# Hybrid attention and retention block: head sums in PSUM, packed constants, later tile chain, one score buffer and five projection banks in short iterations

## What was changed

1. In `ev` the scaling writes `O` in place, and the diagonal products accumulate on it; `ea` then makes one copy, one scaling and one sum instead of a sum over 260 columns, a scaling and a sum, also where there are no off-diagonal steps.
2. Six constants become two transfers, queued behind two loads of x, and the forget column of the weights gets a packed copy.
3. The chain for the next tile's norm (`xl`, `xs`, `xm`, `xn`) comes 14 us later after every fourth tile.
4. The first keys of a new sequence wait for the first two scores of the last head that reads them and not for all; in `order` the scores ahead of them shrink accordingly, and `cum` no longer waits for the end of all products. The order of the pieces at this place changes.
5. In iterations q = 0, 1, 2 ("wide") the scores use only buffer 0, and its other two banks join the projections' rotation, five instead of three; the scores of these iterations also come singly and no longer in pairs (`group`).

The rest of the diff renames semaphores and counters accordingly. The core of it:

```diff
+            more = LAG["x3"] if g % 4 == 3 else 0.0
             if g + 5 < nseq * nt:
-                at(e + LAG["xs"], "xs", g + 5)
-                at(e + LAG["xm"], "xm", g + 5)
-                at(e + LAG["xn"], "xn", g + 5)
+                at(e + more + LAG["xs"], "xs", g + 5)
+                at(e + more + LAG["xm"], "xm", g + 5)
+                at(e + more + LAG["xn"], "xn", g + 5)
             if g + 6 < nseq * nt:
-                at(e + LAG["xl"], "xl", g + 6)
+                at(e + more + LAG["xl"], "xl", g + 6)
...
         if gi % nqs == 0 and gi > 0:
-            b = [("ff", gi), ("fk", gi, 0), ("fk", gi, 1), ("fk", gi, 2), ("fq", gi, 0), ("fq", gi, 1),
-                 ("fq", gi, 2), ("fk", gi, 3), ("cum", gi), ("fq", gi, 3), ("fv", 4 * gi), ("fv", 4 * gi + 1), ("fv", 4 * gi + 2),
-                 ("fv", 4 * gi + 3)]
+            b = [("ff", gi), ("fk", gi, 0), ("fk", gi, 1), ("fq", gi, 0), ("fq", gi, 1), ("fq", gi, 2), ("fk", gi, 2),
+                 ("fk", gi, 3), ("cum", gi), ("fv", 4 * gi), ("fv", 4 * gi + 1), ("fv", 4 * gi + 2), ("fv", 4 * gi + 3),
+                 ("fq", gi, 3)]
...
-        group = 2 if gi is not None and gi % nqs <= 3 else 1
+        group = 2 if gi is not None and gi % nqs == 3 else 1
...
             if f[0] == "fk" and gi is not None and j == 0 and f[1] % nqs == 0:
-                while steps and steps[0] <= last[(gi, min(7, 2 * f[2] + 2))]:
+                while steps and steps[0] <= first[(gi, min(7, 2 * f[2] + 2))] + 1:
                     acc += cost_exp[STEPS[steps[0]][2]]
                     sc(steps.pop(0))
             if f not in gens:
                 gens[f] = unit(f[0], *f[1:], parts=cost_of.get(f[0], (4, 0.43))[0], cost=c)
-            if f[0] == "cum" and f[1] % nqs == 0:
-                while pend:
+            if f[0] == "cum" and f[1] % nqs == 0 and gi is not None:
+                while steps and steps[0] <= first[(gi, 7)] + 1:
+                    acc += cost_exp[STEPS[steps[0]][2]]
+                    sc(steps.pop(0))
+                while pend and pend[0][0] <= first[(gi, 7)] + 1:
                     pv()
             piece = PIECE_OF.get(f[0])
...
-    at(0.005, "c0")
+    at(0.015, "c0")
...
+def wide(it, nseq, nqs):
+
+    return 0 <= it < nseq * nqs and it % nqs <= 2
+
+
+def iteration(s):
+
+    if s[0] in ("ff", "cum", "fk", "fq"):
+        return s[1] - 1
+    if s[0] == "fv":
+        return s[1] // 4 - 1
+    if s[0] == "o":
+        return s[1] // 4 + 1
+    return s[1] // 4
+
...
     USE = {}
+    COUNT = [0] * 5
+    SC_BUF, SC_PREV = [], []
+    SC_FIRST = {}
+    PB_FIRST = {}
+    turn = -1
+    stale = [False, False]
+    seen = [0, 0]
     for s in ORDER:
-        if s[0] in ("ff", "fk", "fq", "fv", "fz", "rk", "rq", "rv", "rz", "o") and s[-1] == 0:
-            USE[s[:-1]] = len(USE)
-        elif s[0] in ("cum", "rs", "ro", "rkv"):
-            USE[s[:-1]] = len(USE)
+        if s[0] == "sc":
+            n = s[1]
+            SC_BUF.append(0 if wide(STEPS[n][0], NSEQ, NQS) else n % 2)
+            SC_PREV.append(seen[SC_BUF[n]])
+            seen[SC_BUF[n]] = n + 1
+            if SC_BUF[n] == 1:
+                if False in stale:
+                    PB_FIRST[n] = (COUNT[3], COUNT[4])
+                stale = [True, True]
+        first_part = s[0] in ("cum", "rs", "ro", "rkv") or s[-1] == 0
+        if s[0] in ("ff", "fk", "fq", "fv", "fz", "rk", "rq", "rv", "rz", "o", "cum", "rs", "ro", "rkv") and first_part:
+            n_bank = 5 if wide(iteration(s), NSEQ, NQS) else 3
+            turn = turn + 1 if turn + 1 < n_bank else 0
+            key = s[:-1]
+            USE[key] = (turn, COUNT[turn])
+            COUNT[turn] += 1
+            if turn >= 3 and stale[turn - 3]:
+                SC_FIRST[key] = seen[1]
+                stale[turn - 3] = False
...
         def bank(*use):
-            return pb[USE[use] % 3]
+            k = USE[use][0]
+            return pb[k][:, :] if k < 3 else sc[1][:, 512 * (k - 3):512 * (k - 2)]
 
         def full(e, *use):
-            e.wait_ge(pb_full[USE[use] % 3], USE[use] // 3 + 1)
+            e.wait_ge(pb_full[USE[use][0]], USE[use][1] + 1)
 
         def freed(e, *use):
-            e.wait_ge(pb_free[USE[use] % 3], USE[use] // 3 + 1)
+            e.wait_ge(pb_free[USE[use][0]], USE[use][1] + 1)
 
         def take(e, *use):
-            if USE[use] >= 3:
-                e.wait_ge(pb_free[USE[use] % 3], USE[use] // 3)
+            k, before = USE[use]
+            if before > 0:
+                e.wait_ge(pb_free[k], before)
+            if SC_FIRST.get(use, 0) > 0:
+                e.wait_ge(expd, SC_FIRST[use])
 
...
+        def first_scores_of(e, gi, h):
+
+            e.wait_ge(scd, 2 * (FIRST[(gi, h)] + 2))
+
...
-                    e.dma_start(out=g1t[:, :], in_=g1t_d[:, :]).then_inc(c_g1, 16)
-                    e.dma_start(out=eye[:, :], in_=eye_d[:, :]).then_inc(c_eye, 16)
-                    e.dma_start(out=fbt[:, :], in_=bass.AP(tensor=fb_d.tensor, offset=0, ap=[[0, 128], [1, FOX_HEADS]])).then_inc(c_const, 16)
-                    e.dma_start(out=triu[:, :], in_=triu_d[:, :]).then_inc(c_const, 16)
-                    e.dma_start(out=tri[:, :], in_=tri_d[:, :]).then_inc(c_const, 16)
-                    e.dma_start(out=small[:, :], in_=small_d[:, :]).then_inc(c_const, 16)
+                    e.dma_start(out=pair[:, :], in_=pair_d[:, :]).then_inc(c_pair, 16)
+                    e.dma_start(out=pack[:, :], in_=pack_d[:, :]).then_inc(c_pack, 16)
...
-                    if n >= 2:
-                        e.wait_ge(expd, n - 1)
+                    if SC_PREV[n] > 0:
+                        e.wait_ge(expd, SC_PREV[n])
+                    if n in PB_FIRST:
+                        for m in range(2):
+                            if PB_FIRST[n][m] > 0:
+                                e.wait_ge(pb_free[3 + m], PB_FIRST[n][m])
...
-                    e.matmul(sc[n % 2][:, lo:512], lhsT=K[re:re + 64, 0, p, k, :], rhs=QS[re:re + 64, p, lo:512],
+                    e.matmul(sc[SC_BUF[n]][:, lo:512], lhsT=K[re:re + 64, 0, p, k, :], rhs=QS[re:re + 64, p, lo:512],
                              start=True, stop=True).then_inc(scd, 1)
-                    e.matmul(sc[n % 2][:, 512 + lo:1024], lhsT=K[ro:ro + 64, 1, po, k, :], rhs=QSW[ro:ro + 64, p % 2, lo:512],
+                    e.matmul(sc[SC_BUF[n]][:, 512 + lo:1024], lhsT=K[ro:ro + 64, 1, po, k, :], rhs=QSW[ro:ro + 64, p % 2, lo:512],
                              start=True, stop=True).then_inc(scd, 1)
...
-                    begin = k == 0 or kind == "d0"
-                    if begin:
-                        if kind == "d0" and gi % NQS > 0:
-                            e.wait_ge(evd, sum(8 for m in range(gi) if m % NQS > 0) + h + 1)
-                        elif 8 * gi + h > 0:
-                            e.wait_ge(addd, 8 * gi + h)
+                    begin = n == FIRST[(gi, h)]
+                    if begin and 8 * gi + h > 0:
+                        e.wait_ge(oud, 8 * gi + h)
+                    if kind == "d0" and not begin:
+                        e.wait_ge(evd, sum(8 for m in range(gi) if m % NQS > 0) + h + 1)
...
-                        src = bass.AP(tensor=win_d.tensor, offset=SRC["ff"], ap=[[D_IN, 128], [128 * D_IN, 8], [1, 8]])
-                        e.dma_start(out=slot(j, 64).rearrange("p (a b) -> p a b", a=8), in_=src).then_inc(c_w[j % N_SLOT], 16)
+                        e.dma_start(out=slot(j, 64), in_=wff_d[:, :]).then_inc(c_w[j % N_SLOT], 16)
...
-                        e.wait_ge(pvd, LAST[(gi - 1, 7)] + 1)
+                        e.wait_ge(pvd, FIRST[(gi - 1, 7)] + 2)
                     if gi > 1:
-                        e.wait_ge(addd, 8 * (gi - 1))
+                        e.wait_ge(oud, 8 * (gi - 1))
...
-                        scores_of(e, gi - 1, min(7, 2 * p + 2))
+                        first_scores_of(e, gi - 1, min(7, 2 * p + 2))
...
                 elif s[0] == "ev":
                     gi, h = s[1], s[2]
-                    q = gi % NQS
-                    e.wait_ge(pvd, FIRST[(gi, h)] + 2 * q)
+                    e.wait_ge(pvd, FIRST[(gi, h)] + 2 * (gi % NQS))
                     e.wait_ge(wd, 6 * (gi + 1))
-                    if 8 * gi + h > 1:
-                        e.wait_ge(epd, 8 * gi + h - 1)
-                    e.tensor_scalar(out=OO[:, h % 2, :, :].rearrange("p a b -> p (a b)"), in0=O[:, 0:260],
-                                    scalar1=Fx[:, gi % 2, h:h + 1], scalar2=None, op0=ALU.mult).then_inc(evd, 1)
+                    e.tensor_scalar(out=O[:, 0:260], in0=O[:, 0:260], scalar1=Fx[:, gi % 2, h:h + 1], scalar2=None,
+                                    op0=ALU.mult).then_inc(evd, 1)
                 elif s[0] == "ea":
                     gi, h = s[1], s[2]
                     n = 8 * gi + h
-                    e.wait_ge(pvd, LAST[(gi, h)] + 1)
                     o = OO[:, h % 2, :, :].rearrange("p a b -> p (a b)")
```

(96 more changed lines are left out.)

39 lines of the change are left out of this document (18 added, 21 removed).

## The program it belongs to

```python
u = rms_norm(h, pre_norm_gain)                          # (B, S, 1024), S = 4096
proj = jnp.einsum('bsd,de->bse', u, w_in)               # 4104 columns
fq, fk, fv, fz, ff, rq, rk, rv, rz = jnp.split(proj, split_points, axis=-1)
# forgetting attention, 8 heads of 64, causal
c = cumsum(log_sigmoid(ff + bias)); logits = q.k/8 + c[t] - c[s]
fox = softmax(logits) @ v * silu(fz)
# retention, 4 heads of 128, with rotary q and k, decayed state, group norm
ret = group_norm(retention(rq, rk, rv)) * silu(rz)
out = concatenate([fox, ret]) @ w_out
h = h + rms_norm(out, post_norm_gain)
```

## The kernel as it stood

| What | Value |
|---|---|
| median of 3 runs | 2299.66 us (2298.91 to 2299.97) |
| the profiled execution | 2295.2 us, span of its slowest core 2293.7 us |
| DVE, ACT, POOL busy | 1241.6, 1497.2, 600.8 us |
| DMA share, 0 to 120 us | 0.95 |
| ACT busy, 120 to 450 and 1160 to 1450 us | 153.48 of 330, 128.47 of 290 us |
| PE's waits for DVE on mm (L1067), the same stretches | 15.2 and 10.0 us |
| PE's waits for DVE on gret (L1053), the same | 4.8 and 4.1 us |

### Its profile

The page is one execution under the profiler, slowest core; times in us unless marked ns, Lnnn a source line. Parts: engine busy times, 40 slices in busy tenths (PEclk is TensorE's granted clock), DMA queues, the critical chain, the costliest instruction groups (busy, mean ns, idle before and its releaser), DMA issues.

```text
span 2293.7 us, 56996 instructions; the slowest of 8 cores (2277.1 to 2293.7 us)
## 1 busy us (share of the span) xinstructions
PE 1995.6 (87%) x17970; PEld 984.3 (43%) x18240; DVE 1241.6 (54%) x3242; ACT 1497.2 (65%) x1958; POOL 600.8 (26%) x839
## 2 busy tenths in 40 slices
PE   3478798989989999999897889899898999999997
PEld 2134353545444444444453434344544444344343
DVE  2473757475654645535416575756556474463444
ACT  1133355666777878879862345566677787887995
POOL 0032414141321402303203242423223041230121
PEclk9789999999999999999979999999999999999998
DMA  8942424242422313313214342424233231320211
GB/s 196 213 102 70 113 64 120 54 117 57 97 75 72 82 43 82 88 22 90 75 15 100 83 108 76 121 63 108 67 90 90 49 94 48 82 71 24 63 41 76
DMA packets 249648, 189.24 MB, mean 83 GB/s; under 512 B 202896, under 2 KB 219408, under 8 KB 249360
## 3 DMA queue, kind: packets, MB, share of 16 engines
q1 hardware_dynamic: 242560, 164.56, 28.0%
q10 hardware_dynamic: 6800, 21.01, 4.3%
HBM read 95.34 MB, written 33.55 MB: 56 GB/s over the span
## 4 chain that ended last, share of the span: by engine, by line
PE 62%; DVE 11%; issue 10%; DMA 7%; ACT 6%; POOL 2%; SPq 1%; DVEq 1%; ACTq 0%; POOLq 0%
PE pb L653 30%; PE O L814 12%; PE sc L787 12%; PE pb L720 5%; ACT PT L938 4%; DMA VA<-w_in 2%; DMA RT<-rot 2%; DVE mm L1067 1%; DVE OO L1152 1%; DVE OO L1154 1%; DVE mixed L1184 1%; DMA y<-xd 1%; DMA uT<-xn 1%; DMA xd<-x 1%; DVE OO L1165 1%
## 5 line engine op out<-in xcount | busy, mean ns | idle before, releaser
L938 ACT ACTIVATE PT<-sc,B 128x1024 bf16<-128x1024 f32 x896 | 974.2, 1114 | 271.0 <-PE O L814 143.2
L653 PE MATMUL pb<-W,uT 128*128 128x512 bf16 x2892 | 768.1, 386 | 76.7 <-DVE mm L1067 34.0
L814 PE MATMUL O<-VA,PT 128*128 128x65 bf16 x8448 | 439.7, 196 | 79.4 <-DVE PT L1134 35.3
L814 PEld LDWEIGHTS O<-VA,PT 128*128 128x128 bf16 x8448 | 336.5, 99 | 318.3 <-issue 278.0
L787 PE MATMUL sc<-QS,K 64*128 64x512 bf16 (+1 forms) x1152 | 410.7, 379 | 41.5 <-ACT PT L938 37.0
L789 PE MATMUL sc<-QSW,K 64*128 64x512 bf16 (+1 forms) x1152 | 412.8, 381 | 0.0
L1208 POOL TENSOR_TENSOR rot<-mm 128x256 bf16<-128x256 f32 x128 | 93.5, 731 | 1189.5 <-DVE mm L1067 1189.5
L653 PEld LDWEIGHTS pb<-W,uT 128*128 128x128 bf16 x3072 | 256.6, 99 | 333.1 <-issue 137.4
L653 PE MATMUL pb<-WO,mixT 128*128 128x512 bf16 x964 | 254.1, 382 | 9.2 <-DVE mm L1067 5.2
L787 PEld LDWEIGHTS sc<-QS,K 64*128 64x128 bf16 x1152 | 95.5, 93 | 376.0 <-issue 366.6
L941 ACT ACTIVATE PT<-sc 128x1024 bf16<-128x1024 f32 x128 | 131.0, 1023 | 119.9 <-PE sc L789 98.3
(11 more groups left out here) (104 smaller groups left out, 2159.2 us busy)
## 6 DMA issues: line engine op xcount, KB each, us to landing
x_s<-x SPq DMA_DIRECT2D x62, 512.0 KB, 3.6
xd<-x SPq DMA_DIRECT2D x62, 512.0 KB, 3.5
y<-xd SPq DMA_DIRECT2D x61, 512.0 KB, 2.7
VA<-w_in ACTq DMA_DIRECT2D x32, 512.0 KB, 14.3
QSW<-QS SPq DMA_DIRECT2D x128, 64.0 KB, 2.0
cst<-cossin SPq DMA_DIRECT2D x64, 96.0 KB, 2.0
VA<-w_out ACTq DMA_DIRECT2D x8, 512.0 KB, 14.4
gfox<-x SPq DMA_DIRECT2D x4, 512.0 KB, 7.7
```

What stands on the lines that cost most here:

```text
L653: ins = e.matmul(out, lhsT=lhsT(kc), rhs=rhs(kc), start=(kc == 0), stop=(kc == 7))
L814: ins = e.matmul(O[:, c0:c0 + 65], lhsT=PT[:, n % 2, b * 512 + t * 128:b * 512 + (t + 1) * 128], rhs=VA[:, 2 * k + b, h, :], start=(begin ...
L938: e.activation(out=PT[:, n % 2, :], in_=sc[n % 2][:, :], func=AF.Exp, scale=0.125, bias=B[:, k, h:h + 1]).then_inc(expd, 1)
```

## On the chip

The kernel now needs 3.2% less time.

The changed kernel takes 2226.26 us (median of 4 runs) beside 2299.28 us of the kernel before on the same chip: ratio 0.968, 95% interval 0.9663 to 0.9697, so 73 us or 3.2% faster, below the forecast range of 2248 to 2296 us. Some executions of any of these kernels fall in a second, slower state (here one of the four, 2423 us), and the ratios are of the fast ones alone.

A forecast was written before the change was run, and what follows sets the result against it. PE was taken to bound the kernel, busy 1995.6 of 2293.7 us. Gains of 17 + 6 + 6 + 3 = 32 us were to bring 2299.7 to 2268 us, range 2248 to 2296.

The forecast's parts named there:

- banks: Wide iterations, first three of each sequence: two more projection banks win half of 34.1 us of bank waits, 17 us.
- boundary: Between the two sequences, 1145 to 1159 us: earlier keys and cum fill PE while ACT runs exponentials, 6 us won.
- head sums: End of each head: a shorter copy replaces the 260-column sum; of 19.1 us of waits, with less DVE work, 6 us.
- start: Kernel start: DMA is 0.95 busy for 120 us on weights, so packed constants win little, 3 us.
- Only idle time can be won: Whole kernel: PE's idle time is what the change can win, PE being busy 1995.6 of 2293.7 us.
- The later tile chain: Norm chain for the next tile, after every fourth tile: its 14 us delay counts as nothing.
- The rival: Wide iterations: one score buffer stops PE 0.3 us on each of 192 steps, 58 us, giving 2326 us; slower 0.09.

## Review

### Why the prediction missed: right direction, wrong places

The prediction was faster by 32 us, to 2268 us, in four terms: banks 17, boundary 6, head sums 6, start 3. Measured was 73 us, to 2226 us, outside its range. The main cause of the outcome is the chain of three DVE operations at the end of each head: with the old sums alone put back the kernel took 2266 us, 40 of the 73 us.

**Head sums, 6 us: the mis-sized term.** The next head may write its products only after the last of the three operations, since that product bank is single. The prediction took the wait of PE that the profile names for it, 19.1 us in all, as what could be won, and compared durations (428 ns against 283); that the copy needn't be awaited it saw, but gave it no price. What counted is the time from the first of the three operations to the next head's products. Of 1.43 us it became 0.96 us: the scaling and the copy read and write different columns, so nothing makes the copy wait, and DVE starts it 0.33 us after the start of a 0.41 us operation. With the same three operations made to wait for each other, and no work added, the kernel took 2264 us, 38 us more. So less work on DVE and the freer early scaling are left with about the 2 us between 2264 and 2266. The named wait showed 14.2 us in the changed kernel and 33.6 in the serial one, a difference of 19 for a cost of 38: of the rest, 11 us were waits under other names and 7.5 us were slower matmuls (2007.3 beside 1999.8 us busy, granted clock 0.975 beside 0.978). The named total was no cap on what could be won.

The Trainium skill, page "VectorE: DVE Perf Modes", section "The DRAIN you can't avoid", tells of a chain of copies whose time was the same with a semaphore after each as with one at the end, and the page draws "Minimize op *count*, not sems" in its rules for kernel authors. Here the measurement differs and decides: with the same count, but each operation waiting for the one just ahead, the starts were 0.515 + 0.398 us apart instead of 0.329 + 0.200. The page's section "Two Vector instructions with no wait between them" and its remark that an operation that is not held starts earlier agree with the trace's 0.33 us behind a 0.41 us operation.

**Only idle time can be won: not so.** The prediction began from PE's idle time as all that the change can win. On the cores whose traces hold every matmul, PE's idle time fell from 276.4 to 223.6 us and its busy time from 2010.7 to 1996.5 us (medians), with the granted clock up from 0.967 to 0.981: 14 us came from the same matmuls taking less time.

**Banks, 17 us: wrong.** The step was that half of 34 us of waits for a projection bank would be won, and that single scores into one buffer cost nothing. With the old three banks, two score buffers and paired scores put back the kernel took 2226.7 us, the same. The waits on the bank did go (18.5 us in the short iterations, q = 0 to 2, of the second sequence). Part came back at once, as DVE, busy for over 60% of those stretches, was late for the next thing too: PE's waits for the mask rose from 11.2 to 19.2 us. In all six short iterations PE's idle time was still 13 us less than with three banks. But its busy time was 9 us more, and there the prediction had a term at nothing: 192 score steps issued singly kept PE busy for 70.0 us, in pairs for 54.4. That these two cancel is read from the traces; no run has one without the other.

**The later tile chain, counted as nothing: wrong.** With the 14 us delay taken out the kernel took 2247 us, 21 us more. The chain's scaling on DVE waited for a statistic (2.1 us in the case shown) while forget sum, residual, state update and mask queued behind it. Over a core PE's waits for DVE behind this scaling were 8.9 us without the delay and none with it. DVE's wait was not removed but moved to where nobody is behind it. The prediction looked only for work on the path, and this was a wait inside a queue off it. The kernel before has 8.4 us of such waits of PE in its trace, so some 9 of the 21 us could have been seen; where the other 12 arise stays open.

**Boundary, 6 us: right place, size off by three.** With the old boundary between the two sequences the kernel took 2244 us, 18 us more. The prediction saw both facts, exponentials at 12.65 of 14 us and a clock of 0.59, but priced one stretch of 14 us; there is a second, and 29 score steps in all run there with no projection beside them. Two matmuls added to each of these steps brought the clock from 0.5 to 1.0 and took 4.5 us off in spite of the added work, so the clock is worth at least that. The other 13 us are most likely projections that now overlap with the exponentials; the added matmuls filled just these 13 us, and what they cost themselves was not separated. PE at 0.50 of its clock looked 89% busy (7.09 of 8 us): busy time without the clock beside it hides this. The clock began to fall in a stretch in which PE was busy 5.30 of 8 us, and with the added matmuls it came back to 1.00. That the clock falls when TensorE has been partly idle and comes back when it is fed agrees with the Trainium skill, page "TensorE: Matmul & The Clock Gate", Part 1, which has the same two levels, 1.2 and 2.4 GHz, and calls the throttled state the default.

**Start, 3 us: wrong sign.** The first iteration began 2.5 us later (83.5 instead of 81.0 us, median of the cores). PE's wait for the first constant was 14.4 us before and 15.5 us after, and one for weights 7.6 and 10.4 us; the constants now stand behind two loads of x in the queue. No run undid this part alone, so the cause stays open.

**The rival**, that PE would stop at the single score buffer for 58 us, did not come true: a step issued singly cost 0.08 us of PE's busy time (70.0 less 54.4 us on 192 steps), not 0.3 us of waiting.

**The sum.** Each part put back alone cost 40 us (head sums), 18 (boundary), 21 (tile chain) and 0 (banks); the start lost 2.5 us; the whole gained 73 us. So the parts overlap by some 4 us, within what these differences are uncertain by.

### What to carry to other kernels

Where an accumulator is single, price a change of the chain that frees it by the latency of that chain, start to start, times the rounds: here 0.38 us on 128 heads is 49 us, of which 38 reached the end. The wait that the profile names is no cap on it. Put independent operations between dependent ones, with no semaphore that the data don't need.

A wait on a resource is worth only what remains when its owner is late for the next thing too, and what the resource is taken from has a price of its own: compare idle and busy time together.

Look in the lists of in-order engines for operations that wait for another engine, and move them to where nothing urgent queues behind them.

### What was not expected of the hardware

DVE starts an operation without a wait before the end of the last one in the record: the 284 ns copy 0.33 us after the start of the 411 ns scaling, and the next sum 0.20 us after the copy, although that sum waits for the scaling's semaphore, which had come by then. With a wait on the operation just ahead the starts are 0.515 and 0.398 us apart, that is 0.10 us after its recorded end. In-place scaling of 260 columns in PSUM took 0.49 us, the same as from PSUM to SBUF (0.487).
